# Expert results added to the output array by the scatter DMA itself, in an eight-core encoder block

## The edit

The gathers `z_load` are gone. `m_D` writes the gated result alone into `zb`, the left half by VectorE and the right half by ScalarE, and the scatter adds it to the rows of `out` in memory (`compute_op=ALU.add`). A scatter waits for the landed scatters of pair m-2 that can touch its rows. The transposes of the next pair alternate tile by tile with the down projections, all their copies are now ScalarE's, the lists are read through ScalarE's DMA queue instead of SyncE's, and the refills of the ring are spread over pairs 1 to 13 (before, pairs 1 to 11).

```diff
+            after = kw.pop("after", ())
...
-                return e.indirect_dma_start(out=out, out_offset=oo, in_=in_, in_offset=io, **k2)
+                k2.update(kw)
+                return e.indirect_dma_start(out=out, out_offset=oo, in_=in_, in_offset=io, **k2)
...
-        def z_load(m):
-            for c in range(3):
-                ix, _g, rd = rows_of(m, c)
-                idma(zb[m % 2][c][:, :], None, out_d[:, :], ix,
-                     rd + ["og%d_%d" % (m % 2, c2) for c2 in range(3)] + (["ox%d" % t for t in range(NT)] if m < 2 else []),
-                     ["z%d_%d" % (m % 2, c)], skip=True)
...
-        def m_T(m):
-            for c in range(3):
+        def m_T(m, cc=(0, 1, 2)):
+            for c in cc:
...
-                    cp("dve" if c else "act", xT[b][:, :, 0:MT], pv, [PN[bk]], ["xT%d_m" % b])
+                    cp("act", xT[b][:, :, 0:MT], pv, [PN[bk]], ["xT%d_m" % b])
...
-                stt(dst, P[bk][:, :], gate, dst, ALU.mult, ALU.add, [PN[bk], zn] + rd, [zn])
-            o = idma(out_d[:, :], ix, z_[:, :], None, rd + [zn], ["og%d_%d" % (m % 2, c)], skip=True)
+                if ch == 0:
+                    ts("dve", dst, P[bk][:, :], gate, None, ALU.mult, None, [PN[bk]] + rd, [zn + "a"])
+                else:
+                    act(dst, P[bk][:, :], AF.Copy, [PN[bk]] + rd, [zn + "b"], scale=gate)
+            prev = ["og%d_%d" % (m % 2, c2) for c2 in (range(3) if c == 2 else (c, 2))] if m >= 2 and c != 2 else \
+                ["og%d_%d" % (m % 2, c2) for c2 in range(3)] if m >= 2 else ["ox%d" % t for t in range(NT)]
+            o = idma(out_d[:, :], ix, z_[:, :], None, rd + [zn + "a", zn + "b"], ["os%d_%d" % (m % 2, c)], skip=True,
+                     after=[S.t(p).w for p in prev], compute_op=ALU.add)
...
-        dma("sp", LTm[:, :, :].rearrange("p e w -> p (e w)"), bass.AP(listd, 0, [[lw, 128], [1, lw]]), reads=rd_list, writes=["LTm"])
+        dma("act", LTm[:, :, :].rearrange("p e w -> p (e w)"), bass.AP(listd, 0, [[lw, 128], [1, lw]]), reads=rd_list, writes=["LTm"])
...
+        refill = [[] for _ in range(NPR + 1)]
+        for i in range(NRING, NE):
+            free = (i - NRING) // 2 + 1
+            refill[max(free, 1 + (3 * (i - NRING)) // 5)].append(i)
         hs_load(0)
-        z_load(0)
         hs_load(1)
-        z_load(1)
         m_T(0)
         hs_load(2)
         for m in range(NPR + 1):
-            if 2 <= m < NPR:
-                z_load(m)
             if m < NPR:
                 m_GU(2 * m)
-            if m >= 1:
-                for c in range(3):
+            for c in range(3):
+                if m >= 1:
                     m_D(m - 1, c)
+                if m + 1 < NPR:
+                    m_T(m + 1, (c,))
+            if m + 3 < NPR:
+                hs_load(m + 3)
             if m < NPR:
                 m_GU(2 * m + 1)
-            if m + 1 < NPR:
-                m_T(m + 1)
-                if m + 3 < NPR:
-                    hs_load(m + 3)
-            if m >= 1:
-                for i in (2 * m - 2, 2 * m - 1):
-                    if i + NRING < NE:
-                        load_w(i + NRING)
+            for i in refill[m]:
+                load_w(i)
```

More of the change, by code:

```diff
@@ L1135, in idma @@
             skip = kw.pop("skip", False)
+            after = kw.pop("after", ())
             def issue(e):
                 k2 = dict(bounds_check=last_token(e), oob_is_err=False) if skip else {}
+                k2.update(kw)
                 return e.indirect_dma_start(out=out, out_offset=oo, in_=in_, in_offset=io, **k2)
             return op("pool", issue,
-                      reads=reads, writes=writes, dma=True, nbytes=fsz(in_) * 2 * 128)
+                      reads=reads, writes=writes, dma=True, nbytes=fsz(in_) * 2 * 128, after=after)
         memset("pool", onesf[:, :], 1.0, ["onesf"])
@@ L1391, in build @@
         for k in range(6):
-            S.alias(["z%d_%d" % divmod(k, 3)],
+            S.alias(["z%d_%d%s" % (divmod(k, 3) + (h_,)) for h_ in "ab"],
                     ["xt2_0", "xt2_1", "g2", "h2t0", "h2t1"] if k < 4 else ["SstA1"] if k == 4 else ["hbA6", "hbA7"])
@@ L1448, in build @@
         y_ops = []
+        new_og = []
         def m_D(m, c):
@@ L1462, in m_D @@
                 dst = z_[:, ch * 512:(ch + 1) * 512]
-                stt(dst, P[bk][:, :], gate, dst, ALU.mult, ALU.add, [PN[bk], zn] + rd, [zn])
-            o = idma(out_d[:, :], ix, z_[:, :], None, rd + [zn], ["og%d_%d" % (m % 2, c)], skip=True)
+                if ch == 0:
[6 more added lines that the diff above has]
+                     after=[S.t(p).w for p in prev], compute_op=ALU.add)
+            new_og.append((c, o))
+            if c == 2:
+                for c2, o2 in new_og:
+                    S.t("og%d_%d" % (m % 2, c2)).w = o2
+                new_og.clear()
             y_ops.append(o)
@@ L1469, in build @@
         lw = 64
-        dma("sp", LTm[:, :, :].rearrange("p e w -> p (e w)"), bass.AP(listd, 0, [[lw, 128], [1, lw]]), reads=rd_list, writes=["LTm"])
+        dma("act", LTm[:, :, :].rearrange("p e w -> p (e w)"), bass.AP(listd, 0, [[lw, 128], [1, lw]]), reads=rd_list, writes=["LTm"])
         for k in range(2):
-            dma("sp", LTs[k * ST:(k + 1) * ST, :, :].rearrange("p e w -> p (e w)"),
+            dma("act", LTs[k * ST:(k + 1) * ST, :, :].rearrange("p e w -> p (e w)"),
                 bass.AP(listd, MT * lw + 16 * k, [[lw, ST], [1, lw]]), reads=rd_list, writes=["LTs%d" % k])
+        refill = [[] for _ in range(NPR + 1)]
+        for i in range(NRING, NE):
+            free = (i - NRING) // 2 + 1
+            refill[max(free, 1 + (3 * (i - NRING)) // 5)].append(i)
         hs_load(0)
-        z_load(0)
         hs_load(1)
-        z_load(1)
         m_T(0)
```

## What the kernel has to compute

```python
x = x + hybrid_mixer(rms_norm(x, norm1_gain), ...)
h = rms_norm(x, norm2_gain)
for gi in range(N_GROUPS):                       # 4 groups of 8 experts
    hid = silu(einsum('td,edf->tef', h, w_gate[gi])) * einsum('td,edf->tef', h, w_up[gi])
    hid = hid * gate[:, gi, :, None]             # 2 nonzero gates for each token
    out = out + einsum('tef,efd->td', hid, w_down[gi])
x = x + out
```

## The kernel as it stood

| | |
|---|---|
| three runs | 1197.03, 1202.29, 1230.7 us (median 1202.29) |
| profiled execution | 1195.71 us, span 1194.1 us on its slowest core, core 5 |
| spans of the eight cores | 1166.2 to 1194.1 us |
| core 5, 880 to 910 us (lists read, first gathers) | PE busy 6.51 us |
| core 5, 950 to 990 us | PE busy 31.40 us, granted clock 0.73, DMA share 1.01 |
| core 5, 990 to 1030 us | PE busy 27.27 us, granted clock 0.71, DMA share 0.92 |
| core 5, 1070 to 1110 us | PE busy 28.88 us, granted clock 0.71, DMA share 0.97 |
| core 5, 1110 to 1150 us | PE busy 32.84 us, granted clock 0.76, DMA share 0.67 |

### One profiled run, no edit

One profiled execution on the slowest core, in us unless ns is written; L12 is line 12 of the kernel. 1 busy time (PEld: TensorE's weight loads), 2 busy tenths in 40 slices (PEclk: granted clock), 3 DMA queues, 4 the chain that ended last, 5 costly groups with the idle time before them and its releaser, 6 DMA issues.

```text
span 1194.1 us, 18941 instructions; the slowest of 8 cores (1166.2 to 1194.1 us)
## 1 busy us (share of the span) xinstructions
PE 894.8 (75%) x5171; PEld 442.1 (37%) x5171; DVE 571.1 (48%) x921; ACT 585.6 (49%) x944; POOL 489.3 (41%) x619
## 2 busy tenths in 40 slices
PE   1597688958988888999884887888306876877785
PEld 0253344422322222323221343444105654545553
DVE  3566547503665666566643345554611332332443
ACT  3569577627999989777782332433202211111110
POOL 3254446611655555333410221431416544445552
PEclk9799899867888888888997676767656777777776
DMA  9728988875667655767653695838895899999843
GB/s 186 144 85 134 129 138 127 145 110 123 112 106 142 109 105 104 116 89 137 118 133 80 121 196 134 176 101 185 216 262 176 282 317 304 301 298 307 275 156 109
DMA packets 94862, 196.65 MB, mean 165 GB/s; under 512 B 21944, under 2 KB 40154, under 8 KB 94692
## 3 DMA queue, kind: packets, MB, share of 16 engines
q0 software_dynamic: 43872, 99.31, 45.1%
q1 hardware_dynamic: 50884, 96.11, 27.4%
HBM read 226.92 MB, written 93.45 MB: 268 GB/s over the span
## 4 chain that ended last, share of the span: by engine, by line
PE 41%; DMA 17%; ACT 16%; DVE 13%; issue 10%; POOL 1%; DVEq 1%; ACTq 0%; SPq 0%; POOLq 0%
PE pb L444 38%; ACT pbuf L421 7%; DMA out<-zb,LTs 5%; DMA zb<-out,LTm 4%; DVE rcb L1015 3%; PE pb L448 3%; DMA xt<-x 3%; DMA v_sp<-vst 2%; ACT sqj L421 2%; DVE zb L440 2%; ACT xT L421 1%; DVE PV L429 1%; DMA qk_sp<-qkst 1%; ACT rso L421 1%; DVE smb L429 1%
## 5 line engine op out<-in xcount | busy, mean ns | idle before, releaser
L421 ACT ACTIVATE pbuf<-pb 128x1024 bf16<-128x1024 f32 x256 | 257.9, 1022 | 57.4 <-PE pb L444 53.3
L444 PE MATMUL pb<-pbuf,vA 128*128 128x512 bf16 x512 | 174.7, 422 | 33.4 <-ACT pbuf L421 31.5
L444 PE MATMUL pb<-qhT,khT 96*128 96x512 bf16 x512 | 174.7, 426 | 4.5 <-issue 4.5
L1015 DVE RECIPROCAL rcb<-pb 64x512 f32<-64x512 f32 x32 | 107.4, 3356 | 94.8 <-PE pb L444 94.5
L444 PE MATMUL pb<-xT,wsl 128*128 128x192 bf16 x1024 | 122.9, 298 | 13.7 <-ACT xT L421 13.7
L444 PEld LDWEIGHTS pb<-xT,wsl 128*128 128x128 bf16 x1024 | 112.7, 119 | 28.4 <-issue 25.8
L421 ACT ACTIVATE sil<-pb 128x384 f32<-128x384 f32 x32 | 15.7, 491 | 180.7 <-PE pb L444 180.7
L444 PE MATMUL pb<-wsl,hid 128*128 128x512 bf16 (+1 forms) x256 | 68.3, 475 | 38.5 <-DVE zb L440 37.1
L548 POOL DMA_DIRECT2D w_bf<-w_exp x112 | 58.5, 528 | 83.7 <-DVE mixM L429 40.1
L444 PEld LDWEIGHTS pb<-pbuf,vA 128*128 128x128 bf16 x512 | 37.1, 98 | 143.2 <-issue 137.2
L429 DVE TENSOR_TENSOR hid<-sil,pb 128x384 bf16<-128x384 f32 x32 | 17.7, 554 | 133.8 <-PE pb L444 133.8
(11 more groups left out here) (171 smaller groups left out, 1572.3 us busy)
## 6 DMA issues: line engine op xcount, KB each, us to landing
w_bf<-w_exp POOLq DMA_DIRECT2D x112, 384.0 KB, 7.7
wsl<-w_bf SPq DMA_DIRECT2D x112, 384.0 KB, 12.6
xt<-x SPq DMA_DIRECT2D x32, 512.0 KB, 7.4
out<-PV SPq DMA_DIRECT2D x16, 512.0 KB, 5.7
wsl<-w_exp POOLq DMA_DIRECT2D x16, 384.0 KB, 9.7
qk_sp<-qkst SPq DMA_DIRECT2D x16, 256.0 KB, 11.8
PV<-qk_sp SPq DMA_DIRECT2D x16, 256.0 KB, 4.7
h_tok<-hb SPq DMA_DIRECT2D x16, 256.0 KB, 5.8
```

The lines of the kernel that those rows point to most:

```text
L421: return op("act", lambda e: e.activation(out=out, in_=in_, func=func, **kw), reads=reads, writes=writes, n=fsz(out))
L444: return op("pe", lambda e: e.matmul(out, lhsT=lhsT, rhs=rhs, start=start, stop=stop), reads=reads, writes=writes, n=fsz(rhs) * (4 if rhs. ...
L1015: op("dve", lambda e, vrows=vrows, srows=srows, ob=ob: e.reciprocal(out=rcb[vrows, :], in_=P[ob][srows, :]), reads=[PN[ob]], writes=["rcb" ...
```

## Measured

Faster: a run takes 2.6% less time than it did.

The changed kernel takes 1166.82 us (median of 4 runs, 1163.62 to 1187.27) against 1199.66 us (median of 4, 1189.92 to 1230.7): ratio 0.9737, 95% interval 0.9681 to 0.9793.

A forecast was written before the change was run, and what follows sets the result against it. The prediction took TensorE to bound all 16 pairs once the gathers went: 232 us plus about 6 us of ramp and waits, 238 instead of 278 us. From about 1200 us this gave 1161 us, range 1142 to 1190 us.

The forecast's parts named there:

- That the gather and its wait are gone: Experts' part: the change takes the gather out of the chain; a scatter waits only for one about 28 us earlier.
- That 50 us of DMA engine time would go: Software DMA queue: without the gathers, 17 of 42 MB, about 50 of 124 us go if adding costs nothing more.
- 180 us of work: Experts' part: what the DMA engines would still need without the gathers, leaving TensorE the limit in all 16 pairs.
- an adding scatter at twice the price: DMA engines: adding at twice a plain scatter's cost brings 50 us back; they need 230 us, about as long as TensorE.
- That TensorE would set the pace in all 16 pairs at 14.5 us: Experts' part: TensorE limits every pair at 14.5 us, 232 us, plus about 6 us of ramp and waits.
- The forecast's pace: Experts' part before, from 1115 us with refills over: TensorE at about 15.5 us a pair, taken as 14.5 after.
- That alternation and shared evacuation give 1 to 1.5 us a pair: TensorE: alternating transposes with down projections and sharing evacuation removes perhaps 1 to 1.5 us of a pair's idle time.
- 2.5 us of idle time in a pair: TensorE's idle time in a pair before, behind VectorE's evacuations and ScalarE's copies, put at 2.5 us.
- That the lists' queue saves 1 or 2 us: Reading the lists on another DMA queue may save 1 or 2 us more.

The follow-up runs named there:

- second profile: The changed kernel run once more, unaltered, on the same chip as the scatter-add alone: 1141.67, 1153.88 and 1154.46 us undisturbed.

## Afterwards

### Why the prediction was right in its time, and where it was wrong

**The main cause.** The gain comes from taking the gather of the result rows, and the wait for it, out of the experts' part. In the kernel before, gathers waited for the scatters of two pairs earlier and VectorE for the gathers. With the gathers put back into the changed kernel it took 1182 us in its fastest execution and 1189.5 us at the median, beside a median of 1187 us for the kernel before on that chip. With the scatter-add alone put into the kernel before it took 1147.9 to 1163.4 us, and the whole change on the same chip 1141.7 to 1154.5 us, leaving out one execution of each in which the cores of one die lagged. The rest of the change is worth 4 us there, less than the spread of either.

**That the gather and its wait are gone: right.** GpSimd's wait for landed scatters fell from 79.4 us on the slowest core before to 3.8 us after. The experts' part, from the first to the last `hid` of a core, fell from 264.3 to 236.1 us at the median of the cores, and the start-up before it, from the last list entry on, by 6.7 us; together 35 us, and the kernel's medians are 33 us apart.

**That 50 us of DMA engine time would go: wrong, and this is the step that failed.** The forecast counted the gathers' 17 MB as saved, which leaves the engines 180 us of work. It named an adding scatter at twice the price as a side case, with 230 us of work. That was the case. The software queue, which carries gathers and scatters, used 124 us of engine time for 41.9 MB before and 124 us for 24.7 MB after. With the scatter writing instead of adding, the queue took 73.8 us for 25.2 MB. So what the gathers gave, 50 us, the addition took: all queues together stood at 232 us before (78.9% of 294 us) and at 238 us after (79.5% of 300 us). Without the addition they stood at 176 us, close to the 180 us of the forecast. The Trainium skill, "DMA: Bandwidth & Descriptors", section "SDMA does more than copy", says that each DMA engine has small compute units in line with its data stream. No trace here shows such a unit by itself; what the traces show is the price, a full set of engines moving 244 to 249 GB/s with the addition and 335 to 343 GB/s without.

**Where the gain came from, if the engines do the same work in time.** From their idle time. In the experts' part of core 5 before, 266 us long, the DMA share was 0.84; in that of core 7 after, 243 us long, it was 0.93. That is 223 and 226 us of work. The share rose from 0.77 to 0.91 between 910 and 950 us and from 0.92 to 1.01 before to 1.01 to 1.03 after between 950 and 1110 us; behind that it was 0.67 before and 0.65 after. Full engines are now the limit: with the addition left out of the scatter the kernel took 1105 to 1116 us, where two versions with it, one with the old order of refills and one with the old order of transposes, took 1144 to 1157 us on the same chip. That the removed wait, and not the removed bytes, made the gain is argued from these equal sums; no run kept the gathers and took only their wait away.

**On which cores it was gained.** Mostly on cores 0 to 3. On the chip that ran the scatter-add alone beside the kernel before, at granted clocks of 0.86 to 0.90, the median span of cores 0 to 3 lay between 1177.5 and 1196.8 us before (seven executions) and between 1145.2 and 1153.6 us with the scatter-add alone (four), about 30 us less; that of cores 4 to 7 lay between 1143.4 and 1149.6 us before and between 1131.0 and 1136.1 us with it, about 11 us less. The wait for landed scatters alone doesn't explain this: with the gathers put back it came to 61 to 84 us of GpSimd's time on cores 0 to 3 and to 71 to 76 us on cores 4 to 7, while the experts' part took 257.5 to 269.4 us on the former and 234.6 to 240.8 us on the latter, against 229.0 to 237.5 us on all eight in a profile of the changed kernel. Why the gathers cost cores 0 to 3 so much more stays open.

**That TensorE would set the pace in all 16 pairs at 14.5 us: wrong.** The number was nearly hit, 15.2 us a pair (236.1 us over the 15.5 pairs between the first and the last `hid`), for another reason. TensorE waited 43.9 us for refilled weights and 20.9 us for gathered tokens. What it needs at most when DMA lets it run is seen with the addition left out: 182.7 to 200.5 us, or 11.8 to 12.9 us a pair. The forecast's pace was read from the end of the experts' part of core 5, at a granted clock of 0.73 to 0.76; over the whole part TensorE was busy for 204.6 us on that core at a clock of 0.74, and for 165.0 us on core 7 after the change at 0.87. So the two errors, TensorE taken as too slow and the DMA engines as too free, cancelled. That the time came out within 6 us of the forecast is in this part luck.

**That alternation and shared evacuation give 1 to 1.5 us a pair: wrong in effect.** The forecast took them from 2.5 us of idle time in a pair; the lines it had give 10.5 us in five pairs, 2.1 us. They did cut TensorE's wait for VectorE (9.9 us against 23.7 us with the transposes in one block), but with the transposes in one block the kernel has a ratio of 0.9673 (0.964 to 0.9707) to the kernel before, not above the 0.9737 (0.9681 to 0.9793) of the whole change. Gaps filled on an engine that waits for DMA buy nothing. The steady refills were worth nothing that shows either: with the old refills the ratio was 0.9732 (0.9682 to 0.9783).

**That the lists' queue saves 1 or 2 us: not shown.** The start-up shrank by 6.7 us, but with the scatter-add alone, where the lists are still on SyncE's queue, it was 31.9 us, as against 30.9 us with the whole change and 37.6 us before. With the gathers put back and the lists on ScalarE's queue it was 33.6 us at the median, 35.6 to 41.2 us on cores 0 to 3 and 28.2 to 31.6 us on cores 4 to 7. So the start-up, too, is longer with the gathers on cores 0 to 3; the six result gathers that no longer stand in front of the later token gathers are one candidate. The Trainium skill, "DMA: Bandwidth & Descriptors", section "Issuing engines are not separate DMA queues", says that transfers issued by different engines share the same 16 DMA engines. No run here moves the lists' queue alone; on the cores where the chain shows it, the list read took 9.25 to 13.24 us from SyncE's queue before, 1.97 to 8.96 us from the same queue with the scatter-add alone, and 5.04 to 8.21 us from ScalarE's queue with the whole change. The queue is thus not needed to explain the shorter read.

**The granted clock is not the cause of the gain.** In the profile before, cores 0 to 3 had a mean clock of 0.88 and cores 4 to 7 of 0.78, and the experts' part took 261.0 to 267.0 us on the former and 259.6 to 267.2 us on the latter. The clock did slow cores 4 to 7: in the four fastest executions of the kernel before on another chip their median span was 1171.2 us at a clock of 0.79 and 1146.3 to 1147.7 us at 0.89. But the kernel's time was 1184.8 us in the first case and 1185.0 to 1187.0 us in the others, as cores 0 to 3 set it. On cores 0 to 3, at 0.88 before and after, the experts' part took 261.0 to 267.0 us before and 234.5 to 238.4 us after.

### What to carry to other kernels

A read-modify-write moved from an engine into the DMA still has to be paid for: here the add cost the DMA engines as much time as the separate read, and the profit went with the removed dependency, as far as the equal engine times tell, and not with the removed bytes. Look at DMA share and GB/s together: here a share of 1.0 stood for about 340 GB/s with plain scatters and for 245 GB/s with adding ones. Look at the cores of both dies and at their clocks before taking a pace from one core. Before polishing the order on the compute engines, check that they, and not the DMA engines, would be the next limit once the first wait is gone.

### What the runs showed of the hardware

- A scatter that adds 4 KB rows of fp32 into memory cost the 16 DMA engines 50 us more than the plain one over a core's 32 experts (124 and 73.8 us in the software queue), and the refills beside it 12 us more (114 and 103 us). The rate of full engines was 335 to 343 GB/s with plain and 244 to 249 GB/s with adding scatters.
- Issuing one such scatter takes GpSimd 1.57 us, against 1.00 us for the plain one: the median of 32 issues of 128 rows, the shortest 1.55 us.
- With the gathers, the two dies differ on the same program at about the same clock. In the profile with the gathers put back, cores 0 to 3 (clock 0.86 to 0.88) took 257.5 to 269.4 us for the experts' part and cores 4 to 7 (0.88) took 234.6 to 240.8 us. Cores 1 and 5 had clocks of 0.86 and 0.87 in that part and took 259.0 and 234.6 us. In the fastest execution of that version, at clocks of 0.87 to 0.89, the spans were 1161.1 to 1180.5 and 1127.4 to 1141.1 us. With the scatter-add the changed kernel's second profile has 229.8 to 230.9 us on cores 0 to 3 and 229.0 to 237.5 us on cores 4 to 7. As the slowest core is what is measured, much of the gain is that this difference goes; why it is there stays open.
